# Input norm of two tiles in turned form, earlier bias tables, and two key heads per product in a two-layer encoder

**Profiler page.** One profiled execution on the slowest core, in us unless ns is written; L12 is line 12 of the kernel. 1 busy time (PEld: TensorE's weight loads), 2 busy tenths in 40 slices (PEclk: granted clock), 3 DMA queues, 4 the chain that ended last, 5 costly groups with the idle time before them and its releaser, 6 DMA issues.

```text
span 916.8 us, 15813 instructions; the slowest of 8 cores (893.6 to 916.8 us)
## 1 busy us (share of the span) xinstructions
PE 875.6 (96%) x6218; PEld 726.7 (79%) x6218; DVE 462.1 (50%) x954; ACT 377.1 (41%) x780; POOL 215.9 (24%) x296
## 2 busy tenths in 40 slices
PE   4999999999999999999999999999989999799994
PEld 4998888898888666666587887999979999564784
DVE  6752100214422577776665556526762344566665
ACT  3442211112322566667754455412444314467442
POOL 2332100111121122474400000112532312442023
PEclk8888888899999999999999999999999999999998
DMA  8614041422350580131300001414233514772031
GB/s 253 219 71 114 13 66 50 129 83 89 92 150 0 77 204 4 27 104 47 115 1 1 1 1 48 116 46 145 92 115 102 155 48 112 149 168 73 2 93 46
DMA packets 77817, 78.45 MB, mean 86 GB/s; under 512 B 13631, under 2 KB 72064, under 8 KB 77744
## 3 DMA queue, kind: packets, MB, share of 16 engines
q1 hardware_dynamic: 75952, 72.07, 29.4%
q10 hardware_dynamic: 1504, 4.32, 1.2%
q0 software_dynamic: 288, 1.05, 0.3%
HBM read 66.09 MB, written 17.23 MB: 91 GB/s over the span
## 4 chain that ended last, share of the span: by engine, by line
PE 90%; DVE 4%; DMA 2%; ACT 2%; issue 1%; POOL 0%; SPq 0%; DVEq 0%; ACTq 0%
PE psum L732 64%; PE psum L891 9%; PE psum L860 9%; PE psum L833 5%; PE psum L742 1%; DMA gT<-ln_in_b 1%; PE psum L901 1%; DMA small<-t5row 1%; ACT kB_hi L1205 1%; DVE gT L1280 0%; DVE qA L1298 0%; DVE hT L1300 0%; PE psum L713 0%; DVE qA L1300 0%; PE psum L840 0%
## 5 line engine op out<-in xcount | busy, mean ns | idle before, releaser
L732 PE MATMUL psum<-w_hi,x_hi 128*128 128x256 f32 (+3 forms) x656 | 186.5, 284 | 1.1 <-DVE x_lo L1388 1.1
L732 PE MATMUL psum<-w_lo,x_hi 128*128 128x256 f32 (+3 forms) x656 | 185.4, 283 | 0.0
L732 PE MATMUL psum<-w_hi,x_lo 128*128 128x256 f32 (+3 forms) x656 | 185.2, 282 | 0.0
L732 PE MATMUL psum<-x_hi,w_hi 128*128 128x512 f32 (+2 forms) x424 | 158.9, 375 | 1.2 <-issue 1.2
L732 PE MATMUL psum<-x_hi,w_lo 128*128 128x512 f32 (+2 forms) x424 | 158.2, 373 | 0.0
L732 PE MATMUL psum<-x_lo,w_hi 128*128 128x512 f32 (+2 forms) x424 | 153.1, 373 | 0.0
L732 PEld LDWEIGHTS psum<-w_hi,x_hi 128*128 128x128 f32 x656 | 127.7, 195 | 1.7 <-issue 1.7
L732 PEld LDWEIGHTS psum<-w_lo,x_hi 128*128 128x128 f32 x656 | 127.7, 195 | 0.0
L732 PEld LDWEIGHTS psum<-w_hi,x_lo 128*128 128x128 f32 x656 | 127.6, 195 | 0.0
L616 POOL TENSOR_TENSOR w_lo<-w_stage,w_hi 128x1024 fp32r<-128x1024 f32 (+1 forms) x29 | 57.5, 1994 | 283.8 <-ACT w_hi L1080 283.8
L616 DVE TENSOR_TENSOR w_lo<-w_stage,w_hi 128x1024 fp32r<-128x1024 f32 (+1 forms) x29 | 50.0, 1743 | 143.4 <-ACT w_hi L1080 143.4
(11 more groups left out here) (171 smaller groups left out, 1395.0 us busy)
## 6 DMA issues: line engine op xcount, KB each, us to landing
w_stage<-w_in SPq DMA_DIRECT2D x20, 512.0 KB, 4.7
w_stage<-w_in SPq DMA_DIRECT2D x26, 256.0 KB, 4.2
rpb_tile<-rpb_col SPq DMA_DIRECT2D x24, 192.0 KB
toep<-rpb_tile SPq DMA_DIRECT2D x4, 1152.0 KB, 12.6
qA<-w_in SPq DMA_DIRECT2D x14, 256.0 KB, 4.6
w_stage<-w_out SPq DMA_DIRECT2D x12, 256.0 KB, 4.8
w_stage<-w_out SPq DMA_DIRECT2D x6, 512.0 KB, 5.8
hT<-x_dram SPq DMA_DIRECT2D x5, 512.0 KB, 7.2
```

The source lines that it names most:

```text
L732: last = nc.tensor.matmul(out, w, x, start=(n == 0 and part != 1), stop=(n == len(pairs) - 1 and part != 0))
```

**Timings so far.**

| | before |
|---|---|
| median of 3 executions (lowest, highest) | 901.44 us (900.41, 918.24) |
| profiled execution, time of its own | among those three; the highest, 918.24 us, is next to its span |
| profiled execution, span of the slowest core | 916.8 us |
| cores 0 to 3, median span and mean granted clock | 914.7 us, 0.954 |
| cores 4 to 7, median span and mean granted clock | 897.2 us, 0.985 |
| PE busy | 875.6 us (96%) |
| DVE / ACT / POOL busy | 462.1 (50%) / 377.1 (41%) / 215.9 (24%) us |

**Computes.**

```python
def trunk(x, ...):
    x = layer_norm(x, ln_in_g, ln_in_b)               # the input norm
    for l in range(2):
        x = encoder_layer(x, ...)

def encoder_layer(x, ...):
    h = x @ w_in                                       # 1024 -> 2912
    # A: window attention, 8 heads, T5 bias from a table, a sink logit per head
    # B: latent attention, 4 heads: 64 "nope" columns and 32 rope columns per head
    # C: attention over a window of a 2-D grid, 4 heads
    o = concat(A * silu(a_g), B * silu(b_g), C * silu(c_g)) @ w_out
    return layer_norm(ALPHA * x + o, ln_g, ln_b)

# in B: the keys of a head are its own 64 columns and 32 that all heads share
ckv = rms_norm(c_kv, kv_norm_g)
k_nope = (ckv @ w_uk).reshape(B, S, 4, 64)
k = concat([k_nope, broadcast(rope(k_r), 4 heads)])
```

**Change tried.** Three parts.

1. Start. Tiles 0 and 1 are brought to mean 0 and deviation 1 in rows by ACT (scale and bias of one value per partition), transposed by PE, and only then multiplied with the gain and given the bias: in PSUM, where the features lie on the partitions, four ACT operations for one half of a tile and four DVE operations for the other. Gain and bias come as columns, by two small loads and one PE transpose. POOL later applies gain and bias to the row copies of these two tiles, which layer 1's residual needs, and ACT stores them after all the other tiles. The broadcast loads of gain and bias now stand behind the first weights and tile 2. The first product of tile 0 can begin with the first half of its features.
2. Layer 2's bias tables for branch A go to rows that are free in layer 2, and are loaded in the middle of the input projection.
3. B's prelude. One product makes the nope keys of two heads (128 output partitions), 4 in place of 8, and those of the first half of the tokens come in the middle of the prelude. In layer 2, ACT and DVE write the shared rope keys of head 0 alone, and POOL copies them to the other heads.

```diff
-KEY_UNITS = [(h, c) for c in range(T // 512) for h in range(B_HEADS)]
+KEY_UNITS = [(hp, c) for c in range(T // 512) for hp in range(B_HEADS // 2)]
-WARM_UP = 40
+WARM_UP, WARM_FIRST = 16, 14
-    steps = [("x", 0), ("x", 1), ("tc", 0), ("tc", 1), ("ta", 0)]
+    steps = [("x", 0), ("tc", 0), ("x", 1), ("ta", 0), ("tc", 1)]
+def rope_heads(s):
+    return 1 if s else B_HEADS
 def latent_order(s):
+    for t in range(NT + 2):
+        steps += [("latT", t)] if t < NT else []
+        steps += [("bq", t - 2)] if t - 2 in OWN[s] else []
+        steps += [("bk", (hp, c)) for hp, c in KEY_UNITS if t == 4 * c + 4]
...
+        def bias_table(s, t):
+            if t == 0:
+                return biasA0
+            if s == 0:
+                return biasA[:, t - 1, :, :]
+            row = (gT[:, 5, :], qkC[:, 0, :], qkC[:, 1, :])[t - 1]
+            return row[:, OWN_TOKENS:OWN_TOKENS + 768].rearrange("p (k n) -> p k n", k=2)
...
 # PE, prelude
+                elif kind == "bk":
+                    hp, c = t
+                    pe.wait_ge(lat_done, lat_no[s, 4 * c + 3])
+                    ps = wait_free(pe, ("bk", s, hp, c))
+                    products(("bk", s, hp, c), ps[:, :], None, [(wuk_sb[:, P * hp:P * hp + P], ckvT[:, 512 * c:512 * (c + 1)])])
-            for h, c in KEY_UNITS:
-                products(("bk", s, h, c), ps[0:NOPE, :], None, [(wuk_sb[:, 64 * h:64 * h + 64], ckvT[:, 512 * c:512 * (c + 1)])])
...
 # ACT, start
+                    def first_row(t):
+                        nc.scalar.activation(row, row, ACT.Identity, bias=ln_nm[:, t:t + 1], scale=ln_rs[:, t:t + 1]).then_inc(first_rows, 1)
+                    def first_columns(t):
+                        ps = wait_full(act, ("xT", s, t, 0))
+                        for c in range(4):
+                            last = nc.scalar.activation(ps[:, q_tile(c)], ps[:, q_tile(c)], ACT.Identity,
+                                                        bias=pre_cols[:, 1, c:c + 1], scale=pre_cols[:, 0, c:c + 1])
...
 # DVE, start
                     input_stats(0)
+                    norm_coef(pre_ln, 0)
                     input_stats(1)
...
+                    first_columns(0)
+                    for hf in range(2):
+                        split_low(dve, s, 0, hf)
+                        low_part(s, 0, (hf,))
+                    for hf in range(2):
+                        split_low(dve, s, 1, hf)
+                    first_columns(1)
+                    low_part(s, 1)
+                    input_stats(2)
+                    inverse_sd(pre_ln, 2, 2)
...
-                    input_norm(0)
...
                     input_norm(2)
...
 # POOL, start
+                        if t in (4, 5):
+                            row = x_place(t - 4)
+                            link(nc.gpsimd.tensor_tensor(row, row, pre_g, ALU.mult))
+                            nc.gpsimd.tensor_tensor(row, row, pre_b, ALU.add).then_inc(first_done, 1)
...
 # POOL, prelude of layer 2, per tile
+                        link(nc.gpsimd.tensor_copy(kB_hi[NOPE:BD, 1:4, q_tile(t)],
+                                                   kB_hi[NOPE:BD, 0:1, q_tile(t)].broadcast_to([ROPE, 3, P])))
+                        link(nc.gpsimd.tensor_copy(kB_lo[0][NOPE:BD, 1, q_tile(t)], kB_lo[0][NOPE:BD, 0, q_tile(t)]))
+                        nc.gpsimd.tensor_copy(kB_lo[1][NOPE:BD, :, q_tile(t)],
+                                              kB_lo[0][NOPE:BD, 0:1, q_tile(t)].broadcast_to([ROPE, 2, P])).then_inc(rope_heads_done, 1)
...
 # SP
+                    if s and i == 7:
+                        sp.wait_ge(y_stored, 16 * tiles_of_runs(s))
+                        wait_full(sp, ("xT", s, NT - 1, 1))
+                        for t in (1, 2, 3):
+                            load_bias(s, t)
```

More of the change, by code:

```diff
@@ L242, in early_split @@
     return (n - 3, n - 2) if NQ[s] > 2 else (n + LAG_T - 1, n + LAG_T)
-FAST_TILES, POOL_TILE = (0, 2), 1
-SHARED_TILES = tuple(t for t in range(NT) if t not in FAST_TILES)
-WARM_UP = 40
+COLUMN_TILES, FAST_TILE = (0, 1), 2
+SHARED_TILES = tuple(t for t in range(NT) if t not in (*COLUMN_TILES, FAST_TILE))
+WARM_UP, WARM_FIRST = 16, 14
 WARM_BETWEEN = 4
 def first_order():
-    steps = [("x", 0), ("x", 1), ("tc", 0), ("tc", 1), ("ta", 0)]
+    steps = [("x", 0), ("tc", 0), ("x", 1), ("ta", 0), ("tc", 1)]
     for n in range(2, NT - 1):
@@ L267, in latents @@
     return [(t, BT_KV, KV_RANK, t) for t in range(NT)] + [(t, 0, Q_RANK, NT + l) for l, t in enumerate(OWN[s])]
+def rope_heads(s):
+    return 1 if s else B_HEADS
 def latent_order(s):
-    return [x for t in range(NT + 2) for x in (("latT", t), ("bq", t - 2)) if x[1] in (range(NT) if x[0] == "latT" else OWN[s])]
+    steps = []
+    for t in range(NT + 2):
+        steps += [("latT", t)] if t < NT else []
+        steps += [("bq", t - 2)] if t - 2 in OWN[s] else []
+        steps += [("bk", (hp, c)) for hp, c in KEY_UNITS if t == 4 * c + 4]
+    return steps
 def out_order(s):
@@ L474, in encoder_kernel @@
                         uses.take(("latT", s, t), 4 + t % 4)
-                    for l in range(NQ[s]):
-                        take_mm(("bq", s, l))
-                    for h, c in KEY_UNITS:
-                        take_mm(("bk", s, h, c))
+                    for kind, t in latent_order(s):
+                        if kind == "bq":
+                            take_mm(("bq", s, OWN[s].index(t)))
+                        elif kind == "bk":
+                            take_mm(("bk", s, *t))
                     for l in range(NQ[s]):
@@ L571, in encoder_kernel @@
         lat_no = Numbered([(s, t) for s in range(RUNS) for t in range(NT)])
-        b_hi_no = Numbered([x for s in range(RUNS) for x in [("latT", s, t) for t in range(NT)] +
-                            [("bk", s, h, c) for h, c in KEY_UNITS] +
+        b_hi_no = Numbered([x for s in range(RUNS) for x in
+                            [("latT", s, t) if kind == "latT" else ("bk", s, *t) for kind, t in latent_order(s) if kind != "bq"] +
                             [("bqT", s, l) for l in range(NQ[s])]])
@@ L802, in dense_score @@
                 _, qt, h = u
+                if i == 1 and rope_heads(s) == 1:
+                    pe.wait_ge(rope_heads_done, NT)
                 if h == 0:
@@ L922, in first_scores, with first_product @@
                             window_scores(s, i)
+                def first_product():
+                    key = ("tc", s, 0)
+                    ps = wait_free(pe, key)
+                    for hf in range(2):
+                        pe.wait_ge(w_split[hf], split_no[s, "tc"])
+                        wait_read(pe, ("xT", s, 0, hf))
+                        products(key, ps[:, 0:UW], hf,
+                                 [p for k in range(4 * hf, 4 * hf + 4)
+                                  for p in ((x_hi[:, 0, k, :], w_hi[:, 0, k, :]), (x_hi[:, 0, k, :], w_lo[:, 0, k, :]),
+                                            (x_lo[:, 0, k, :], w_hi[:, 0, k, :]))])
                 if s == 0:
@@ L933, in _ @@
                                 x_tiles((t,))
+                                if t == 0:
+                                    keep_warm(bank[3], WARM_FIRST)
+                                continue
+                            if (v, t) == ("tc", 0):
+                                first_product()
                                 continue
@@ L1018, in _ @@
             act.dma_start(ident[:, :], c_ident).then_inc(ident_loaded, 16)
+            for k, row in enumerate((ln_in_g, ln_in_b)):
+                act.dma_start(rinv_wide[KC * k:KC * k + KC, 0:P], row.rearrange("(c p) -> c p", p=P)).then_inc(cols_loaded, 16)
             act.wait_ge(pre_mem, 2)
@@ L1065, in _, with split_high @@
             pieces = [[0, 0], [0, 0]]
-            def split_high(s, i):
+            def split_high(s, i, parts=(0, 1)):
                 u = units(s)[i]
@@ L1074, in split_high @@
                     wait_full(act, last_use(s - 1, units(s - 1)[NU - 2 + i]))
-                for hf in range(2):
+                for hf in parts:
                     k = stage_no(s, i)
@@ L1119, in _ @@
                     ready_rows(NT)
+                    for t in COLUMN_TILES:
+                        act.wait_ge(first_done, t + 1)
+                        act.dma_start(x0_dram[q_tile(t), :], x_place(t)).then_inc(x0_stored, 16)
                     split_high(s, 2)
@@ L1196, in _ @@
                         for kind, t in latent_order(s):
+                            if kind == "bk":
+                                hp, c = t
+                                ps = wait_full(act, ("bk", s, hp, c))
+                                for j in range(2):
+                                    last = nc.scalar.activation(kB_hi[0:NOPE, 2 * hp + j, 512 * c:512 * (c + 1)],
+                                                                ps[NOPE * j:NOPE * j + NOPE, :], ACT.Copy)
+                                last.then_inc(b_hi_done, 1)
```

(50 more changed lines are left out.)

96 lines of the change are left out of this document (59 added, 37 removed).

**Effect.** Faster: a run takes 1.1% less time than it did.

| | before | after |
|---|---|---|
| median of 5 executions (lowest, highest) | 918.24 us (900.41, 942.26) | 891.66 us (889.46, 908.46) |
| ratio, 95% interval | | 0.989 [0.986, 0.991] |
| profiled execution, time of its own | | 889.46 us |
| profiled execution, span of the slowest core | 916.8 us | 887.6 us |
| cores 4 to 7, mean of their spans | 896.4 us | 885.4 us |

The ratio is the measure: 0.989 of 901 us is 10 us less, so the kernel is faster by 1.1%.

A forecast was written before the change was run, and what follows sets the result against it. PE, busy for 96% of the span, was taken as the bound, leaving little beyond its idle time near the three parts and the dropped products. 901.4 - 4 - 1 - 2 - 2 = 892.4 us; predicted 892.5 us, range 886 to 899.

The forecast's parts named there:

- The bias tables: Layer 2, branch A: with the tables loaded beforehand, nearly all of PE's one 4.4 us wait goes, -4 us.
- The start: Input norm: tiles 0 and 1 turned some 8 us earlier, mostly lost to a new wait for tile 2, -1 us.
- Layer 1's prelude: Halving the 8 key products frees 3.5 us, but evictions stay and queries queue behind them, -2 us.
- Layer 2's prelude: Smaller rope evictions on ACT and four fewer products give perhaps 3 us, unless POOL's copies come late, -2 us.
- The way to slower: POOL's extra passes hold PE up to 10 us at tiles 4 to 6, its copies delay layer 2's scores: about 907 us.

**Why the prediction was right or wrong.**

**The main cause.** The kernel became 1.1% faster (ratio 0.989, interval 0.986 to 0.991) above all because PE no longer waits in layer 2 for the bias tables of branch A, which were loaded only when the projection had ended. The stage of layer 2's branches A and C took 45.5 us before and 38.9 us after in the mean of cores 4 to 7, 6.6 of the 11.0 us that these cores' spans lost. With the late loads alone put back into the new kernel, the stage took 42.5 us in the mean, 3.7 us more.

**The total** was forecast at 892.5 us, in a range of 886 to 899, and came out at 891.66 us. The terms behind it were less good than their sum: two were too small by 2.6 and 0.6 us, one too large by 0.7, and the start's gain was lost again elsewhere, which no term foresaw. That the sum came out so near is partly luck.

**The bias tables: minus 4 us forecast, 6.6 measured.** The mechanism was right, the term was mis-sized, and this is the step that failed. The prediction took one core's wait of 4.4 us as the whole cost. First, the wait is not the same on all cores: it was 3.1 to 6.0 us on cores 4 to 7 before, and 1.2 to 3.3 us when the late loads were put back, as the tables land at other times. Second, on all four of these cores before, PE's granted clock fell to 0.50, 1.2 GHz, at the wait; where it fell, the stage was longer by the wait and 1.3 to 2.1 us more, and on a core where it stayed at 1.00, by the wait and 0.4 us. With the wait filled by idle transposes in the kernel before, the clock stayed at 1.00 on five cores without a wait left, and the stage took 42.5 us there, the 38.9 us of the new kernel and 3.7 us of filling. The Trainium skill, "TensorE: Matmul & The Clock Gate", section "HAM oscillation — how this bites in real kernels", describes the same: a gap in which TensorE is idle puts it back to half its clock, and the work behind the gap pays for it. The trace agrees, with 0.50 over 780 to 784 us behind core 5's wait of 4.4 us.

**The start: minus 1 us forecast, 1.1 to 1.8 measured in its stage, and nothing in the span.** The forecast that most of the early lead would be given back was right, the account of how was wrong. It put tile 2 at 31 to 32 us, behind almost the same work of DVE, with PE idle ahead of it. On core 5 it came at 26.4 us, with an idle time of 1.5 us. The step that failed is that DVE's work stays the same: before, DVE's two norm passes over tile 0 took 3.46 and 3.25 us, and the new start does without them; for tile 2 the same passes took 1.28 us each, before and after alike. Tile 0's were slow because POOL ran its own passes over tile 1 at the same time (hardware, below). The lead of some 6 us at tile 2 then shrank at two places: tile 3 came 7.7 us behind tile 2, as DVE takes up the stats, gain and the rest of tile 3 only after tile 2's norm, and tile 6 came 7.6 us behind tile 5, where a tile's work is 6.5 us, since POOL's extra passes stood ahead of its bias pass. With these passes moved behind the others, tile 6 came 1.1 us earlier, but PE then had a new wait of 1.9 us at the end of the stage. The lower clock before (0.50 from 19 to 25 us on core 5) is at most a part of what the new start gains by: with PE's idle time at the start filled in the kernel before and the clock at 1.00, the stage shortened by 0.9 us at most, because PE then stood for DVE.

What was gained there was lost again where no term looked for it: with the new start, the 768 products of layer 1's output projection took 90.8 instead of 89.6 us and the 192 of layer 2 23.6 instead of 23.4 us, with no wait of PE among them and a clock of 1.00. With the old start alone put back, the spans of cores 4 to 7 were 885.1 us in the mean, against 885.4 us.

**Layer 1's prelude: minus 2 us forecast, 2.6 measured.** The mechanism held and the size was a little small. The 8 key products were 16 matmuls that took 6.9 us, near the 7 us of the forecast, and half of them frees 3.4 us. New waits of PE, 0.7 us for POOL's pass over the queries and 0.3 us for ACT's eviction of a latent tile, take 0.8 us of it back, net of one of 0.2 us that went; the forecast had named the key evictions on DVE and the queries. With the third part alone undone, the stage was again 27.9 instead of 25.3 us on every core.

**Layer 2's prelude: minus 2 us forecast, 1.3 measured.** The size was near, the split was wrong. The fewer products were given a share of the gain; they have none here. With two heads per product but all four rope heads written by ACT and DVE, the prelude took 19.6 to 19.9 us, 2.1 us more than before the change. Some of that is a fall of the clock in that run, but at most about 1 us: 3.5 us over the new kernel, less 2.6 us of longer evictions. ACT sets the pace for much of this stage: each product is followed by two evictions of 0.59 us, and PE's longest wait, 1.8 us in the new kernel and 2.4 us in that run on core 5, is for a latent tile that ACT evicts. That the evictions moved into the middle hold the latent tiles up is read from this order and was not tried alone. It is the rope eviction of 0.27 instead of 0.59 us, eight times, that turned the stage into a gain. These times are what an operation's width asks for, not its partitions: 32x512 took 0.59 us, as 64x512 did. By the Trainium skill, "VectorE: DVE Perf Modes", section "The TRN2 errata — SBUF-src ops pay a fixed extra latency per instruction", a ScalarE operation out of PSUM costs 172 cycles and one per element at 1.2 GHz, an estimate of 0.57 us for 512 and 0.25 us for 128 elements; the trace, with 0.59 and 0.27 us, agrees within 0.03 us.

**The way to slower,** POOL late at the start and in the prelude, 907 us: at the start it costs about 1 us at tile 6, in place of up to 10, and in layer 2's prelude PE's wait for POOL was 0.4 us. Not seen.

**What stays open.** Why the same products follow each other some 1.6 ns later with the new start, 1.5 us in all, is open. It comes with that part and not with the other two, as it stayed when either of those was undone. The first part also adds a small buffer ahead of others in SBUF; whether their places matter was not tried. At the layer boundary PE waits for 2.7 to 4.4 us in several pieces in every kernel, and the clock falls there on most cores (0.66 over 650 to 655 us on core 4 of the new kernel, 332.3 us for the stage) and not on others. With the new start and no fall the stage took 330.9 to 331.2 us, with a fall 330.7 to 332.3 us, so that this explains up to about 1 us on single cores and not the difference between the two starts: the old start without a fall took 329.7 us.

**What to carry to other kernels.**

Price a wait of TensorE by the wait and by the clock behind it, and read it on several cores: the wait for three table loads that were issued late differed from 1.2 to 6.0 us here, and a place that was free early enough to load into removed it. Where a stage is paced by evictions, as layer 2's prelude was here, fewer and wider products won nothing by themselves; count evictions by their width. After a change, time the stages that it did not touch, too: here one of them gave a part's whole gain back. Before carrying over a pass's duration from one place to another, look at whether another engine ran beside it.

**What the runs showed of the hardware.**

A DVE pass over 128x1024 with two inputs takes longer beside a POOL pass. In the kernel before, core 5, tile 0's first norm pass with POOL at work beside it, and tile 2's two passes with POOL idle (tile 0's second pass took 3.25 us, beside a second POOL pass of 3.21 us):

```profile
12.38 3.46 DVE L1298 SCALAR_TENSOR_TENSOR qA<-qA,ln_mv,gT 128x1024 f32<-128x1024 f32 x1 [1.73 <-DMA gT<-ln_in_b]
12.42 2.34 POOL L1651 TENSOR_TENSOR qA<-qA,gT 128x1024 f32<-128x1024 f32 x1 [11.47 <-DMA gT<-ln_in_b]
...
28.10 1.28 DVE L1298 SCALAR_TENSOR_TENSOR qA<-qA,ln_mv,gT 128x1024 f32<-128x1024 f32 x1
29.41 1.28 DVE L1300 SCALAR_TENSOR_TENSOR qA<-qA,ln_rs,gT 128x1024 f32<-128x1024 f32 x1
```

The 3.46 us are close to the 2.34 of POOL and the 1.28 of DVE one after the other, 3.62. On core 4 the same DVE pass began 0.27 us ahead of POOL's, and there it was POOL's that took longer, 3.23 instead of 2.34 us:

```profile
10.30 1.28 DVE L1298 SCALAR_TENSOR_TENSOR qA<-qA,ln_mv,gT 128x1024 f32<-128x1024 f32 x1 [1.18 <-DMA gT<-ln_in_b]
10.57 3.23 POOL L1651 TENSOR_TENSOR qA<-qA,gT 128x1024 f32<-128x1024 f32 x1 [9.62 <-ACT qA L1012]
```

That is how the Trainium skill, "SBUF — State Buffer", section "Who interferes with whom", has it: the port pair that VectorE and GpSimd share is locked by one instruction at a time, and the other waits. The trace agrees within 0.2 us on core 5, 3.46 against 3.62 us.

The clock also fell without a long wait: in layer 2's prelude with all rope heads on ACT and DVE, it was 0.58 over 805 to 809 us on core 5, where PE had worked in short pieces from 802 us on, with waits of 0.6, 0.2 and 0.8 us, the last of them ending at 805.3 us. It need not fall behind waits of a microsecond and more either: behind the 1.8 and 1.7 us in the new kernel's prelude it stayed at 1.00 on all eight cores, and with the tables loaded late it fell in the same prelude on cores 5, 6 and 7.
